# The first operands of a decoder trunk in one transfer, the first weight part made by VectorE, and ten matmuls of zeros ahead

**Profiler page.** One profiled execution on the slowest core, in us unless ns is written; L12 is line 12 of the kernel. 1 busy time (PEld: TensorE's weight loads), 2 busy tenths in 40 slices (PEclk: granted clock), 3 DMA queues, 4 the chain that ended last, 5 costly groups with the idle time before them and its releaser, 6 DMA issues.

```text
span 298.4 us, 3860 instructions; the slowest of 8 cores (291.1 to 298.4 us)
## 1 busy us (share of the span) xinstructions
PE 273.2 (92%) x1410; PEld 229.8 (77%) x1410; DVE 200.2 (67%) x290; ACT 168.2 (56%) x229; POOL 45.2 (15%) x56
## 2 busy tenths in 40 slices
PE   1899999989999999999997788997999999999981
PEld 0688888669999999999896565675888888876750
DVE  1568307066821264459999996899897878886973
ACT  3475767564121433335565282876877767676762
POOL 6000000100113233143021220007101102020100
PEclk9999999999999979999999597999999999999999
DMA  6999896528301200012229987579999999999801
GB/s 144 311 303 330 259 306 205 143 70 211 141 12 61 72 0 2 7 64 72 70 83 316 281 304 220 188 193 271 310 280 336 334 330 351 316 311 335 299 19 70
DMA packets 17219, 59.18 MB, mean 198 GB/s; under 512 B 2336, under 2 KB 2592, under 8 KB 17200
## 3 DMA queue, kind: packets, MB, share of 16 engines
q1 hardware_dynamic: 17200, 58.94, 63.2%
HBM read 58.41 MB, written 0.52 MB: 197 GB/s over the span
## 4 chain that ended last, share of the span: by engine, by line
PE 55%; DMA 17%; DVE 16%; issue 5%; ACT 4%; POOL 1%; SPq 1%; DVEq 0%; ACTq 0%
PE psum L1082 18%; DMA raw<-w_all 15%; PE psum L986 13%; PE psum L1212 6%; DVE rc_lo L696 4%; PE psum L1235 3%; PE psum L1005 2%; PE psum L1106 2%; PE psum L1140 2%; DVE rb_lo L696 2%; PE psum L1158 2%; DMA x_raw<-xt 2%; DVE sp L863 2%; PE psum L1031 1%; DVE sp_lo L881 1%
## 5 line engine op out<-in xcount | busy, mean ns | idle before, releaser
L696 DVE TENSOR_TENSOR rc_lo<-raw,rc_hi 128x1024 fp32r<-128x1024 f32 x49 | 60.1, 1257 | 8.1 <-ACT rc_hi L510 7.3
L696 DVE TENSOR_TENSOR rb_lo<-raw,rb_hi 128x1024 fp32r<-128x1024 f32 x39 | 46.9, 1221 | 23.4 <-ACT rb_hi L510 22.9
L510 ACT ACTIVATE rc_hi<-raw 128x1024 fp32r<-128x1024 f32 x49 | 50.3, 1056 | 10.4 <-DMA raw<-w_all 10.4
L1082 PE MATMUL psum<-xt_hl,rb_hi 128*128 128x352 f32 (+2 forms) x224 | 52.6, 321 | 1.3 <-DVE rb_lo L696 1.0
L510 ACT ACTIVATE rb_hi<-raw 128x1024 fp32r<-128x1024 f32 x39 | 40.6, 1055 | 18.2 <-PE psum L1082 10.7
L1082 PEld LDWEIGHTS psum<-xt_hl,rb_hi 128*128 128x128 f32 x224 | 38.4, 191 | 1.9 <-DVE rb_lo L696 1.4
L1082 PE MATMUL psum<-xt_hl,rb_lo 128*128 128x352 f32 (+2 forms) x112 | 35.5, 317 | 0.0
L986 PE MATMUL psum<-wv_hi,xt_hl 128*128 128x512 f32 x112 | 35.1, 393 | 0.0
L498 POOL TENSOR_TENSOR m_buf<-m_buf 128x512 f32<-128x512 f32 x8 | 13.8, 1728 | 88.1 <-ACT m_buf L666 88.1
L986 PEld LDWEIGHTS psum<-wv_hi,xt_hl 128*128 128x128 f32 x112 | 21.1, 188 | 4.7
L986 PE MATMUL psum<-wv_lo,xt_hl 128*128 128x512 f32 x56 | 21.9, 392 | 0.0
(11 more groups left out here) (182 smaller groups left out, 556.7 us busy)
## 6 DMA issues: line engine op xcount, KB each, us to landing
raw<-w_all SPq DMA_DIRECT2D x91, 512.0 KB, 9.5
row<-x_rows SPq DMA_DIRECT2D x9, 512.0 KB, 6.6
x_raw<-xt SPq DMA_DIRECT2D x7, 520.0 KB, 13.0
raw<-w_all SPq DMA_DIRECT2D x2, 256.0 KB, 4.7
x_tok<-x_rows SPq DMA_DIRECT2D x1, 512.0 KB, 5.0
g_final_b<-g_final SPq DMA_DIRECT2D x1, 512.0 KB, 10.8
out<-o_buf SPq DMA_DIRECT2D x2, 256.0 KB, 2.6
x_raw<-xt SPq DMA_DIRECT2D x1, 256.0 KB, 6.1
```

Source lines behind the costliest of these rows:

```text
L510: nc.scalar.activation(parts(n)[0], raw[raw_slot(n)][:], ACT.Copy).then_inc(hi_done, 1)
L696: nc.vector.tensor_tensor(lo, raw[raw_slot(n)][:], hi.bitcast(F32), ALU.subtract).then_inc(lo_done, 1)
L1082: ins = nc.tensor.matmul(dst, w, x, start=(k == 0 and i == 0), stop=(k == KT - 1 and i == len(passes) - 1))
```

**Old kernel.**

| what | before |
|---|---|
| median of 3 runs (range) | 298.06 us (297.76 to 300.15) |
| the profiled execution, its time | 300.18 us |
| its span, slowest core (all cores) | 298.4 us (291.1 to 298.4) |
| TensorE matmul busy | 273.2 us, 92% |
| VectorE busy | 200.2 us, 67% |
| ScalarE busy | 168.2 us, 56% |
| HBM read | 58.41 MB, 197 GB/s over the span |
| chain that ended last, by engine | PE 55%, DMA 17%, DVE 16% |
| mean granted TensorE clock by core | 0.971 to 0.984 |

**Task.**

```python
h = jnp.concatenate([meta, x], axis=1)                  # 1040 x 1024
u = rms_norm(h, g_mix[i]) @ w_in[i]
c_b, c_c, c_x, p_in, q, k, v = jnp.split(u, SPLITS, axis=-1)
y_conv = c_b * causal_dwconv(c_c * c_x, w_conv[i])
y_pool = multiscale_pool(p_in, w_pool[i], pool_scale[i])
y_attn = stick_breaking_attention(to_heads(q), to_heads(k), to_heads(v))
h = h + jnp.concatenate([y_conv, y_pool, y_attn], axis=-1) @ w_out[i]
m = rms_norm(h, g_mlp[i]) @ w_up[i]
h = h + jnp.square(jax.nn.relu(m)) @ w_down[i]
return rms_norm(h, g_final)[:, N_META:]
```

**Change tried.** One DRAM tensor `head` of 128 x 792 fp32 holds the first half of the first weight chunk (512 columns), the first 272 columns of x and the gain of the first k tile. It is loaded by one transfer in place of three (the half chunk, the x part, `vec`). `vec` is loaded seven issues later than the first. The other half of the chunk now signals `raw_loaded[0]`. VectorE, and no longer ScalarE, copies the first weight tile to its hi part, while ScalarE begins with the first part of x. TensorE, as soon as VectorE has cleared a tile of bf16 zeros, runs ten matmuls of 128x128 by 128x512 zeros into PSUM bank 7, whose content the first real matmul there replaces (`start=True`).

```diff
@@ -66,6 +66,9 @@
 CW = 1024
 
 
+HEAD_X = 272
+HEAD_G = BANK + HEAD_X
+HEAD_W = HEAD_G + 8
 ROW_RING = 4
 ROW_OWN, ROW_META, ROWS = NB, NB + 1, NB + 2
 
@@ -77,7 +80,7 @@
     return MLP_AT + MLP.index((kind, f, j))
 
 
-def trunk(nc, xt, x_rows, vecs, w_pool, g_final, w_all, out):
+def trunk(nc, head_in, xt, x_rows, vecs, w_pool, g_final, w_all, out):
 
     cursor = [-(-nc.sbuf_base // 64) * 64]
 
@@ -128,6 +131,7 @@
     kf = at("kf", [P, 2, 352], F32, KF)
     ones = at("ones", [P, P], F32, KF)
     neg_f = at("neg_f", [P, P], F32, KF + P * 4)
+    zeros_bf = at("zeros_bf", [P, BANK], BF16, KF + 2 * P * 4)
     ones_r = at("ones_r", [P, P], F32R, KF + 2048)
 
     o = AR
@@ -173,6 +177,7 @@
               for i in range(RING_B)]
     ring_c = [(at(f"rc_hi{i}", [P, CW], F32R, XT + i * HI_LO), at(f"rc_lo{i}", [P, CW], F32R, XT + i * HI_LO + HI_LO // 2))
               for i in range(RING_C)]
+    head = at("head", [P, HEAD_W], F32, RING + 2 * HI_LO)
     raw = [at(f"raw{i}", [P, CW], F32, RAW + i * 4096) for i in range(4)]
     raw += [at(f"raw{i}", [P, CW], F32, KR + (i - 4) * 4096) for i in range(4, 7)]
     raw += [at(f"raw{i}", [P, CW], F32, KR + 2 * KHALF + (i - 7) * 4096) for i in range(7, 11)]
@@ -228,8 +233,19 @@
     UNITS = [("pool", 0), ("pool", 1)] + K_UNITS[:2] + [("map", 0)] + K_UNITS[2:] + CONV_UNITS
     UNIT_ATTN = UNITS.index(("k", 2, 0))
     UNIT_CONV = UNITS.index(("cc", 0))
-    X_PARTS = [(0, 0, 272), (0, 272, 256), (0, 528, LP - 528)] + [(k, 0, LP) for k in range(1, KT)]
+    X_PARTS = [(0, 0, HEAD_X), (0, HEAD_X, 256), (0, HEAD_X + 256, LP - HEAD_X - 256)] + [(k, 0, LP) for k in range(1, KT)]
     FIRST = sum(k == 0 for k, _, _ in X_PARTS)
+    WARM_STEPS = 10
+
+    def value_raw(k):
+        return head[:, 0:ATTN] if k == 0 else raw[k // 2][:, (k % 2) * ATTN:(k % 2 + 1) * ATTN]
+
+    def x_part(i):
+        k, c0, w = X_PARTS[i]
+        return head[:, ATTN:ATTN + w] if i == 0 else x_raw[:, k, c0:c0 + w]
+
+    def x_gain(k):
+        return head[:, HEAD_G:HEAD_G + 1] if k == 0 else vec[:, G_MIX + k:G_MIX + k + 1]
 
 
     TILES = [(7, 6, 5), (4,), (3,), (2,), (1,), (0,), (-1,)]
@@ -325,7 +341,7 @@
         vec_loaded, map_loaded, x_tok_loaded, g_final_loaded = (
             sem("vec_loaded"), sem("map_loaded"), sem("x_tok_loaded"), sem("g_final_loaded"))
         x_loaded = [sem(f"x_loaded{i}") for i in range(len(X_PARTS))]
-        wv_half_loaded, packed = sem("wv_half_loaded"), sem("packed")
+        head_loaded, wv_first_made, packed, zeros_made = sem("head_loaded"), sem("wv_first_made"), sem("packed"), sem("zeros_made")
         raw_loaded = [sem(f"raw_loaded{i}") for i in range(len(raw))]
         wv_hi_done, wv_lo_done = sem("wv_hi_done"), sem("wv_lo_done")
         consts_made, tri_made, dve_step, pool_step = sem("consts_made"), sem("tri_made"), sem("dve_step"), sem("pool_step")
@@ -393,13 +409,12 @@
                 n = N_META if i == ROW_META else P
                 sp_eng.dma_start(row[i % ROW_RING][0:n, :], x_rows[i, 0:n, :]).then_inc(row_loaded[i % ROW_RING], 16)
 
-            sp_eng.dma_start(raw[0][:, 0:ATTN], w_all[0, :, 0:ATTN]).then_inc(raw_loaded[0], 16)
-            load_x(0)
-            sp_eng.dma_start(vec[:], vecs).then_inc(vec_loaded, 16)
+            sp_eng.dma_start(head[:], head_in).then_inc(head_loaded, 16)
             for i in range(1, FIRST):
                 load_x(i)
-            sp_eng.dma_start(raw[0][:, ATTN:CW], w_all[0, :, ATTN:CW]).then_inc(wv_half_loaded, 16)
+            sp_eng.dma_start(raw[0][:, ATTN:CW], w_all[0, :, ATTN:CW]).then_inc(raw_loaded[0], 16)
             load_x(FIRST)
+            sp_eng.dma_start(vec[:], vecs).then_inc(vec_loaded, 16)
             for j in range(1, V_CHUNKS):
                 load_chunk(j)
                 load_x(FIRST + 2 * j - 1)
@@ -519,20 +534,17 @@
 
             nc.scalar.preload_act_table_set("sqrt_and_others")
             for k in range(KT):
+                if k == 1 or k and k % 2 == 0:
+                    act.wait_ge(raw_loaded[raw_slot(k // 2)], loaded(k // 2))
+                if k >= 1:
+                    nc.scalar.activation(wv_hi[:, k, :], value_raw(k), ACT.Copy).then_inc(wv_hi_done, 1)
                 if k == 1:
-                    act.wait_ge(wv_half_loaded, 16)
-                elif k % 2 == 0:
-                    act.wait_ge(raw_loaded[raw_slot(k // 2)], loaded(k // 2))
-                nc.scalar.activation(wv_hi[:, k, :], raw[k // 2][:, (k % 2) * ATTN:(k % 2 + 1) * ATTN],
-                                     ACT.Copy).then_inc(wv_hi_done, 1)
-                if k == 0:
                     act.wait_ge(vec_loaded, 16)
                 for i, (kk, c0, w) in enumerate(X_PARTS):
                     if kk != k:
                         continue
-                    act.wait_ge(x_loaded[i], 16)
-                    nc.scalar.activation(xt_hl[:, 0, k, c0:c0 + w], x_raw[:, k, c0:c0 + w], ACT.Copy,
-                                         scale=vec[:, G_MIX + k:G_MIX + k + 1]).then_inc(x_hi_done, 1)
+                    act.wait_ge(head_loaded if i == 0 else x_loaded[i], 16)
+                    nc.scalar.activation(xt_hl[:, 0, k, c0:c0 + w], x_part(i), ACT.Copy, scale=x_gain(k)).then_inc(x_hi_done, 1)
             for i in range(ROW_RING):
                 square(i)
             split_hi(4)
@@ -696,17 +708,23 @@
                 nc.vector.tensor_tensor(lo, raw[raw_slot(n)][:], hi.bitcast(F32), ALU.subtract).then_inc(lo_done, 1)
 
             nc.vector.memset(r_tok[:], 0.0).then_inc(sq_zero, 1)
-            dve.wait_ge(vec_loaded, 16)
+            nc.vector.memset(zeros_bf[:], 0.0).then_inc(zeros_made, 1)
+            dve.wait_ge(head_loaded, 16)
+            nc.vector.tensor_copy(wv_hi[:, 0, :], value_raw(0)).then_inc(wv_first_made, 1)
+
             for k in range(KT):
-                dve.wait_ge(wv_hi_done, k + 1)
-                nc.vector.tensor_tensor(wv_lo[:, k, :], raw[k // 2][:, (k % 2) * ATTN:(k % 2 + 1) * ATTN],
-                                        wv_hi[:, k, :].bitcast(F32), ALU.subtract).then_inc(wv_lo_done, 1)
+                if k == 0:
+                    dve.wait_ge(wv_first_made, 1)
+                else:
+                    dve.wait_ge(wv_hi_done, k)
+                if k == 1:
+                    dve.wait_ge(vec_loaded, 16)
+                nc.vector.tensor_tensor(wv_lo[:, k, :], value_raw(k), wv_hi[:, k, :].bitcast(F32), ALU.subtract).then_inc(wv_lo_done, 1)
                 for i, (kk, c0, w) in enumerate(X_PARTS):
                     if kk != k:
                         continue
                     dve.wait_ge(x_hi_done, i + 1)
-                    nc.vector.scalar_tensor_tensor(xt_hl[:, 1, k, c0:c0 + w], x_raw[:, k, c0:c0 + w],
-                                                   vec[:, G_MIX + k:G_MIX + k + 1], xt_hl[:, 0, k, c0:c0 + w].bitcast(F32),
+                    nc.vector.scalar_tensor_tensor(xt_hl[:, 1, k, c0:c0 + w], x_part(i), x_gain(k), xt_hl[:, 0, k, c0:c0 + w].bitcast(F32),
                                                    ALU.mult, ALU.subtract).then_inc(x_lo_done, 1)
             dve.wait_ge(consts_made, 2)
             nc.vector.tensor_scalar(neg_one[:], ones[:], -1.0, None, ALU.mult).then_inc(tri_made, 1)
@@ -997,8 +1015,11 @@
                         ins = nc.tensor.matmul(psum[:, bank, 0:w], ones_r[0:n, :], d[0:n, c0:c0 + w], start=(i == 0), stop=(i == 1))
                 ins.then_inc(row_ready, 1)
 
-            for i, (x, w, x_done, w_done) in enumerate(((0, wv_hi, x_hi_done, wv_hi_done), (0, wv_lo, x_hi_done, wv_lo_done),
-                                                        (1, wv_hi, x_lo_done, wv_hi_done))):
+            pe.wait_ge(zeros_made, 1)
+            for _ in range(WARM_STEPS):
+                nc.tensor.matmul(psum[:, NB - 1, :], zeros_bf[:, 0:P], zeros_bf[:], start=True, stop=True)
+            for i, (x, w, x_done, w_done) in enumerate(((0, wv_hi, x_hi_done, wv_first_made), (0, wv_lo, x_hi_done, wv_lo_done),
+                                                        (1, wv_hi, x_lo_done, wv_first_made))):
                 pe.wait_ge(w_done, 1)
                 for b in range(NB):
                     pe.wait_ge(x_done, next(n for n in range(FIRST) if keys(b).stop <= sum(X_PARTS[n][1:])) + 1)
@@ -1269,7 +1290,7 @@
     def array(name, shape, kind="ExternalInput"):
         return nc.dram_tensor(name, shape, F32, kind=kind).ap()
 
-    trunk(nc, array("xt", [P, KT, LP]), array("x_rows", [ROWS, P, D]), array("vecs", [P, NVEC]),
+    trunk(nc, array("head", [P, HEAD_W]), array("xt", [P, KT, LP]), array("x_rows", [ROWS, P, D]), array("vecs", [P, NVEC]),
           array("w_pool", [len(WINDOWS), HD, HD]), array("g_final", [D]), array("w_all", [CHUNKS, P, CW]),
           array("out", [P, D], "ExternalOutput"))
     return nc
@@ -1316,7 +1337,12 @@
         rows[:NB] = shifted[N_META:].reshape(NB, P, D)
         rows[ROW_OWN] = np.asarray(x)[0].reshape(NB, P, D)[:, c * OWN:(c + 1) * OWN].reshape(P, D)
```

(7 more changed lines are left out.)

**Predicted.** It took loads, then TensorE, to bound the start; about 2.1 us from zeros and 0.9 to 1.5 from x made 3.0 to 3.6, trimmed to 3.0 of 298.06: 295.1 us, range 293.6 to 297.3.

**Effect.** The edit saved 1.2% of the run time.

| what | before | after |
|---|---|---|
| median of 4 runs each (range) | 298.01 us (297.76 to 300.15) | 295.25 us (294.13 to 311.45) |
| median without the 311.45 us | 298.01 us | 295.04 us |
| ratio after to before (95% interval) | | 0.9884 (0.9849 to 0.9918) |
| spans of the eight cores, profiled execution | 291.1 to 298.4 us | 289.6 to 292.4 us |
| matmul instructions | 1410 | 1420 |

The kernel is 1.2% faster, about 3.5 us by the ratio and 3.0 us by the medians.

A forecast was written before the change was run, and what follows sets the result against it.

The forecast's parts named there:

- The bound: At the start, loads bind first, then TensorE; the chain begins with the third part of x, landing 6.08 us after issue.
- the first weight and the first part of x matter little: At ScalarE, at 4.06 and 5.08 us before; said to matter little because TensorE waits for the third part of x anyway.
- The earlier x: Loads at the start: x parts issued two transfers earlier, 0.9 us; third part to land 0.9 to 1.5 us sooner.
- The zeros: TensorE's idle start: ten zero matmuls from about 1.5 to 5.6 us; twelve slow real matmuls gain 0.17 each, about 2.1 us.
- The second k tile's parts are there early enough: After TensorE's first k tile: the second tile's parts are loaded in time; no size given.
- later stages pass the shift on: After the values: VectorE and the weight stream are gated by what came before, so most of 3.0 to 3.6 us is kept.
- the eight cores would share the rate of the weight stream: Later weight loads: their rate is shared by eight cores, so a little is taken off, leaving 3.0 us expected.
- extra stretch at half clock: Slowest core: the shift moves or adds a half-clock slice, costing about 3.5 us, time 301.5 us; slower by over 1%: 0.06.

**Why the prediction was right, and which of its terms were not.**

**The cause.** The kernel gained because TensorE began the second k tile of the value stage 3.1 us earlier (12.95 us in place of 16.05, means over eight cores), and had no gap from there to the end of the values, so that the 3 us arrived unchanged at the output projection (163.7 us in place of 166.7). At that tile two thirds come from the operands and one third from the matmuls of zeros: with the zeros left out of the changed kernel the second tile began at 14.05 us and the kernel took 297.3 us beside 299.0 of before (ratio 0.9944, interval 0.9903 to 0.9986); with the zeros added to the kernel before, and nothing else, it took 299.4 us beside the same 299.0 (ratio 0.9993, interval 0.9963 to 1.0022). The changed kernel has 0.9884 (0.9849 to 0.9918), so by the time the two shares are about equal, but these intervals are too wide to tell a third from a half.

**The bound was named rightly.** The prediction said that the third part of x sets the start and that the first weight and the first part of x matter little. With the first weight given back to ScalarE the first real matmul came 0.5 us earlier and the second tile at the same 13.0 us; the time kept a ratio of 0.990.

**The earlier x was put too low.** The prediction took 0.9 to 1.5 us for the third part of x. ScalarE began it 1.7 us earlier (6.81 us against 8.48, medians of eight cores). It is issued two places earlier, 0.9 us; the rest came from what no longer lies in front of it. With the small transfer alone put back in second place the part came 0.68 us later, of which 0.47 is its place among the issues. That leaves by difference about 1.0 us, again 0.47 of it a place, for one transfer in place of two; what this gave by itself was not tried.

**The zeros were put too high, and their condition was missing.** The prediction gave them 12 x 0.17 us, about 2.1 us, as a term that adds to the others. (On the slowest core before, ten of the twenty matmuls behind the third part of x ran slow and not twelve, but from start to start the twenty took 6.80 us where at 0.23 us each they would take 4.7, so the 2.1 us stand.) They gave 1.1 us on top of the loads and, in the median core, 0.7 us without them (0.3 by the mean), with no gain in the time. That ten of them bring the engine up in time was right: behind them the first four real matmuls took 1.20 us on two cores, 0.3 us each, and the next eight with the lo weight 2.03 us on all. Three things were overlooked. First, with the operands close together TensorE worked from 6.2 us almost without gaps and reached its full rate by itself after eight to fourteen matmuls. Second, about 0.5 us of what the zeros save at the first k tile goes into the wait for the second, told below; without the zeros there was no such wait. Third, what the zeros reach can be lost in the waits behind them. With the zeros alone, the waits for x were 0.3 to 2.4 us each, the granted clock fell to a mean of 0.65 to 0.89 on all eight cores between 5.7 and 13 us, and on one core eleven matmuls ran at about 0.43 us each again; in the changed kernel it stayed at 1.00 on all eight. Where the limit lies these runs don't show: one core of the changed kernel waited 1.29 us once and kept 1.00, while with the small transfer put back in second place a core with waits of 0.68 and 0.88 us fell. At one column a cycle, 512 columns would take 0.427 us at 1.2 GHz and 0.213 us at 2.4 GHz, so the rows' 0.43 us is the lower level and 0.23 us is near the upper one. The Trainium skill, on the page "TensorE: Matmul & The Clock Gate", under "Wait — 56ns, not 53.3ns?", gives 426.7 and 215.7 ns from start to start for these two levels at 512 columns. The zeros of this case agree, starting 0.43 us apart; the real ones, at 0.23, are a little above the second figure.

**"The second k tile's parts are there early enough" failed by a little.** TensorE waited up to 1.07 us for them, 0.5 us in the mean of the cores, a wait that the kernel before did not have. The profile names the gains' transfer, which landed at about 10.1 us; with all gains moved into the first transfer the second tile still began at 12.9 us, since its x lands at the same time. This is the new limit of the start.

**The errors cancelled.** 0.9 to 1.5 us for x and 2.1 for the zeros made 3.0 to 3.6; measured were 2.0 us for the operands (earlier x, and matmuls that follow each other sooner) and 1.1 for the zeros, 3.1 together. That the sum fits is in part luck: one term was too low by about as much as the other was too high. The prediction's statement that later stages pass the shift on was right as far as the output projection. It took off a little because the eight cores would share the rate of the weight stream; no run here shows that. The feared extra stretch at half clock on the slowest core did not come: the cores' mean granted clocks were 0.977 to 0.986 in the profiled execution, 0.971 to 0.984 before.

**What stays open.** Whether the last microsecond at the start always arrives at the end: without the zeros, with ScalarE's first weight and with all gains together, the medians were 297.3, 296.5 and 296.5 us beside 299.0 of before, with intervals of the ratios of about 0.2 to 0.4% on each side, and the kernel with the small transfer second began its second tile 0.9 us late and still measured 0.9896.

**What to carry to other kernels.**

Idle time of TensorE before its first operands can be used to bring its clock up, but here it paid only where the real work followed closely (1.1 us at the start, against a ratio of 0.9993 with waits of up to 2.4 us behind the fill). So first bring the operands together, then fill what is left, and look at the granted clock of the stretch behind the fill. Two measures that cure the same slow matmuls don't add; run each alone before their gains are summed. Name the one part that the engine waits for last, here the third part of x, and order the issues for it; making the first one ready 0.5 us sooner brought nothing here.

**What the runs showed of the hardware that was not expected.**

The granted clock doesn't show the slow start. Without the zeros TensorE's first eight matmuls took 0.44 us each, the rate of 1.2 GHz, and the granted clock of all eight cores still reads 1.00 from 5.7 to 13 us, as it does in the kernel before; in these traces only a fall after the full rate was reached is seen there. A slow start is read from the time from one matmul to the next.

VectorE's copy of the first weight, 128x512 fp32 to fp32r between SBUF tiles, took 0.43 us on the one core where its data came before GpSimd's two clears of `q_hi` and `q_lo` began, and 1.50 to 2.01 us on the seven others, where it ended at about 6.06 us whether it had begun at 4.06 or at 4.56. VectorE on core 0 and core 5 of the changed kernel:

```profile
3.65 0.43 DVE L713 CAST wv_hi<-head 128x512 fp32r<-128x512 f32 x1 [2.42 <-DMA head<-head]
```

```profile
4.56 1.50 DVE L713 CAST wv_hi<-head 128x512 fp32r<-128x512 f32 x1 [3.33 <-DMA head<-head]
```

and GpSimd on the same two cores:

```profile
3.72 0.51 POOL L465 TENSOR_SCALAR_AFFINE_SELECT neg_f<-neg_f 128x128 f32<-128x128 f32 x1
4.18 0.95 POOL L468 MEMSET q_hi<- 128x1024 f32 x1
5.07 0.95 POOL L468 MEMSET q_lo<- 128x1024 f32 x1
```

```profile
3.71 0.29 POOL L465 TENSOR_SCALAR_AFFINE_SELECT neg_f<-neg_f 128x128 f32<-128x128 f32 x1
3.95 0.95 POOL L468 MEMSET q_hi<- 128x1024 f32 x1
4.83 0.95 POOL L468 MEMSET q_lo<- 128x1024 f32 x1
```

On core 0 the copy came first, and GpSimd's operation took 0.51 us instead of 0.29 and its clears began 0.23 us later; on core 5 the clears came first, and the copy ended 0.28 us after the second. The Trainium skill, on the page "SBUF — State Buffer", under "SBUF: two separate sides", says that GpSimd and a VectorE operation in a mode that uses two ports share a port pair as an exclusive lock: whoever starts first holds it for the whole instruction, and the other waits. The traces agree in both directions that the second waits. They differ in how long: on core 4 the copy had been waiting since 4.06 us, and it ended only after both clears, not after the one that ran when it came. No run moved the clears, so this is read from the traces alone; it cost nothing here, as the first weight was not on the path.
